# Squares of the next keys' inputs moved from GpSimd to ScalarE in a decoder layer's forgetting attention

**Profiler page.** How to read it: one execution, slowest core, us unless ns; L and a number is a source line. 1 busy time by engine, 2 the same in 40 slices (tenths; PEclk the granted TensorE clock), 3 DMA queues, 4 the chain that set the end, 5 groups by cost and what they waited for, 6 DMA issues and landing times.

```text
span 3067.2 us, 43652 instructions; the slowest of 8 cores (3037.3 to 3067.2 us)
## 1 busy us (share of the span) xinstructions
PE 2680.7 (87%) x13806; PEld 1052.0 (34%) x14072; DVE 1321.6 (43%) x1586; ACT 1736.0 (57%) x2341; POOL 506.5 (17%) x286
## 2 busy tenths in 40 slices
PE   4899989999999999999999999999754697988997
PEld 1344434333333333333333323232211243433443
DVE  5544123544435344453545555554345424343332
ACT  2433376665657556565666666666755663655521
POOL 4641022211112112121122222221000000000000
PEclk9999999999989899998999999999977699999998
DMA  8730224222233335344232010110231334334353
GB/s 263 234 122 30 69 90 130 67 78 51 72 81 82 83 56 97 81 100 83 47 65 79 28 56 31 53 45 12 83 106 60 117 100 152 107 117 138 106 173 119
DMA packets 187432, 280.64 MB, mean 91 GB/s; under 512 B 58832, under 2 KB 99024, under 8 KB 186320
## 3 DMA queue, kind: packets, MB, share of 16 engines
q1 hardware_dynamic: 162128, 215.44, 22.8%
q0 software_dynamic: 3488, 29.89, 5.6%
q10 hardware_dynamic: 21600, 32.52, 3.0%
HBM read 265.74 MB, written 55.05 MB: 105 GB/s over the span
## 4 chain that ended last, share of the span: by engine, by line
PE 68%; ACT 9%; DVE 9%; issue 8%; DMA 3%; POOL 2%; ACTq 0%; DVEq 0%; SPq 0%; POOLq 0%
PE psall L801 13%; PE psall L780 9%; PE psall L841 7%; PE psall L869 6%; PE psall L1579 4%; PE psall L647 4%; PE psall L1554 4%; PE psall L1565 3%; ACT arena L990 3%; DMA arena<-xT 2%; PE psall L710 2%; PE psall L831 2%; PE psall L654 2%; POOL arena L1385 1%; PE psall L837 1%
## 5 line engine op out<-in xcount | busy, mean ns | idle before, releaser
L990 ACT ACTIVATE arena<-psall 128x1024 bf16<-128x1024 f32 x960 | 918.0, 1025 | 336.0 <-PE psall L780 332.8
L801 PE MATMUL psall<-arena 128*128 128x512 bf16 (+2 forms) x1995 | 620.7, 389 | 61.6 <-DVE arena L1348 25.5
L780 PE MATMUL psall<-arena 64*128 64x512 bf16 (+3 forms) x2112 | 418.9, 391 | 77.1 <-ACT arena L990 55.9
L1405 POOL TENSOR_TENSOR arena<-arena 128x4096 bf16<-128x4096 f32 x30 | 210.4, 7015 | 533.2 <-DMA arena<-xT 533.2
L780 PEld LDWEIGHTS psall<-arena 64*128 64x128 bf16 x2112 | 109.4, 93 | 512.2 <-issue 504.5
L841 PE MATMUL psall<-arena 128*128 128x512 bf16 x932 | 257.2, 425 | 2.8 <-issue 1.9
L801 PEld LDWEIGHTS psall<-arena 128*128 128x128 bf16 x2112 | 146.2, 99 | 293.8 <-issue 241.0
L869 PE MATMUL psall<-arena 128*128 128x512 bf16 x931 | 232.9, 395 | 5.0 <-issue 4.4
L1554 PE MATMUL psall<-arena 128*128 128x512 bf16 x687 | 174.2, 396 | 28.0 <-DMA arena<-Wg_b 13.8
L1420 POOL CAST arena<-arena 128x512 bf16<-128x512 f32 x120 | 68.7, 615 | 673.8 <-DVE arena L1310 417.8
L647 PE MATMUL psall<-arena 128*128 128x512 bf16 (+1 forms) x784 | 176.5, 382 | 1.4 <-issue 0.4
(11 more groups left out here) (175 smaller groups left out, 3420.2 us busy)
## 6 DMA issues: line engine op xcount, KB each, us to landing
arena<-xT SPq DMA_DIRECT2D x42, 2048.0 KB, 8.6
arena<-Wg_b SPq DMA_DIRECT2D x88, 256.0 KB, 2.7
arena<-Wu_b SPq DMA_DIRECT2D x88, 256.0 KB, 2.7
arena<-Wd_b SPq DMA_DIRECT2D x176, 128.0 KB, 2.2
arena<-w SPq DMA_DIRECT2D x4, 2048.0 KB, 15.7
D_s<-arena ACTq DMA_DIRECT2D x16, 512.0 KB, 2.7
arena<-x_own SPq DMA_DIRECT2D x16, 512.0 KB, 7.6
out<-arena POOLq DMA_DIRECT2D x16, 512.0 KB, 3.0
```

What stands on the lines that cost most here:

```text
L780: mm = e.matmul(S_ps[u % 2][:, 512 * hh + c0:512 * (hh + 1)], KX[s % 2][rows, hp, 128 * kt:128 * (kt + 1)], q, start=True, stop=(s >= 2))
L801: mm = e.matmul(O_ps[:, 512 * hh + c0:512 * (hh + 1)], VX[s % 2][:, kt, 2 * hp + hh, :], PT[u % 3][:, 512 * hh + c0:512 * (hh + 1)], start ...
L990: e.activation(out=PT[u % 3], in_=S_ps[u % 2], func=AF.Exp).then_inc(a_exp, 1)
L1405: e.tensor_tensor(out=XSQ, in0=XT, in1=XT, op=ALU.mult).then_inc(p_xsq, 1)
```

**Timings so far.**

- time, median of 3 runs: 3120.77 us (3066.77 to 3179.73)
- the profiled execution's own time: 3068.99 us
- its span, slowest core (all cores 3037.3 to 3067.2): 3067.2 us
- TensorE (PE) busy: 2680.7 us, 87%
- ScalarE (ACT) busy: 1736.0 us, 57%
- VectorE (DVE) busy: 1321.6 us, 43%
- GpSimd (POOL) busy: 506.5 us, 17%
- chain that ended last: PE 68%, ACT 9%, DVE 9%, issue 8%, POOL 2%

**Computes.**

```python
def rmsnorm(x, g):
    xf = x.astype(jnp.float32)
    y = xf * lax.rsqrt(jnp.mean(xf * xf, axis=-1, keepdims=True) + RMS_EPS)
    return (y * g.astype(jnp.float32)).astype(x.dtype)
...
h = rmsnorm(x, g_mix_pre[layer])
proj = h @ w_in[layer]
fq, fk, fv, fgate, dq, dk, dv = jnp.split(proj, split_points, axis=-1)
log_f = jax.nn.log_sigmoid((fgate + b_f[layer]).astype(jnp.float32))
...
# forgetting attention: causal softmax with a decay, 8 heads of 64, 16384 positions
s = jnp.einsum('bhqd,bhkd->bhqk', qi, k).astype(jnp.float32) * scale
s = s + ci[..., :, None] - c[..., None, :]
p = jax.nn.softmax(s, axis=-1)
o = jnp.einsum('bhqk,bhkd->bhqd', p.astype(v.dtype), v)
```

**Change tried.** The single GpSimd instruction that squares a block of 128 x 4096 values is gone. ScalarE squares the same block in eight instructions of 128 x 512, one at each of eight successive units, behind the exponential of that unit. For the blocks after the first these units begin 16 units behind the preceding block's `St`. The last of the eight signals TensorE, as the GpSimd instruction did; the waits for the input and for the buffer of the squares stand in front of the first.

```diff
+        squares_at = {}
+        for b in range(NB):
+            u = unit_of["St", 0, 0] - 14 if b == 0 else unit_of["St", b - 1, 0] + 16
+            assert u + 8 <= unit_of["St", b, 0]
+            for kc in range(8):
+                squares_at[u + kc] = b, kc
...
                 if k == "St":
-                    e.wait_ge(p_xsq, b + 1)
+                    e.wait_ge(a_xsq, b + 1)
...
+                if u in squares_at:
+                    b, kc = squares_at[u]
+                    if kc == 0:
+                        e.wait_ge(d_x, 16 * (b + 1))
+                        if b >= 1:
+                            e.wait_ge(t_st, b)
+                    ins = e.activation(out=XSQ[:, kc, :], in_=XT[:, kc, :], func=AF.Square)
+                    if kc == 7:
+                        ins.then_inc(a_xsq, 1)
...
         def pool_forgetting(e):
             wait_own(e)
 
-            def squares(b):
-                e.wait_ge(d_x, 16 * (b + 1))
-                if b >= 1:
-                    e.wait_ge(t_st, b)
-                e.tensor_tensor(out=XSQ, in0=XT, in1=XT, op=ALU.mult).then_inc(p_xsq, 1)
-
...
-            squares(0)
             for b in range(NB):
                 normed(b)
-                if b + 1 < NB:
-                    squares(b + 1)
                 filled(b)
```

More of the change, by code:

```diff
@@ L266, in build_program @@
                                                  sem("d_otd"))
-        d_x, p_xsq, t_st, a_ln, a_rstd, v_ht, p_ht = (sem("d_x"), sem("p_xsq"), sem("t_st"), sem("a_ln"),
+        d_x, a_xsq, t_st, a_ln, a_rstd, v_ht, p_ht = (sem("d_x"), sem("a_xsq"), sem("t_st"), sem("a_ln"),
                                                       sem("a_rstd"), sem("v_ht"), sem("p_ht"))
```

**Estimate beforehand.** It took TensorE and ScalarE as level in plain attention units, with ScalarE waiting only at projections. Unhidden squares of 27 us (later slots) and 16 us (earlier) gave about 43 us on 3069 us; forecast 3120 us, range 3070 to 3185.

**After the run.** Change in run time: +0.93%.

The changed kernel took 3101.49 us in the median of 5 runs (3089.74 to 3287.72), the kernel before 3120.77 us. Their ratio is 1.0093, 95% interval 1.0059 to 1.0127: the change made the kernel 0.9% slower, some 28 us. In the profiled execution the span of the slowest core went from 3067.2 to 3090.9 us.

A forecast was written before the change was run, and what follows sets the result against it.

The forecast's parts named there:

- The removal is worth nothing: GpSimd's 30 squaring instructions, 210.4 us in sum, lie off the path, so dropping them gains almost nothing.
- A square costs 0.53 us of ScalarE: On ScalarE, each of 240 added 512-column squares takes 0.53 us of its queue, about 127 us in sum.
- Of eight squares three are hidden and five cost 1.9 us per block, 27 us in the later slots: Later slots: some three squares hide beside projections; five stay, 5 x 0.53 - 2 x 0.4 = 1.9 us, times 14.
- a lead of 0.4 us: Units beside projections: ScalarE gains an estimated 0.4 us there, which shortens each gap; subtracted twice per block.
- 1 us per block in the earlier slots, 16 us: Earlier slots: dilated batches hide more of the squares, leaving about 1 us times 16, so 16 us.
- The late input as a way to a slower kernel: ScalarE's squares wait for late input and nothing is hidden: 127 us more, 3195 us; slower had chance 0.25.
- The sum and the figure: Whole kernel: about 43 us, 1.4%, expected on the profiled 3069 us; 3120 us forecast, with earlier runs between 3067 and 3180.

**Why the prediction was right in its mechanism and wrong in its size and its figure.**

**The main cause.** The change makes the kernel 0.9% slower (28 us) mainly because the squares stand between the exponentials of ScalarE's queue, at units where TensorE has nothing but the score and value matmuls to do. TensorE's waits for the exponential rose from 61.9 to 81.7 us in the mean of the cores. With the same squares moved beside projections they were 69.9 us and the kernel 0.36% slower in place of 0.93%; with no squares at all 59.9 us, and the time that of before (0.9998). A smaller second cause is that the input of some squares lands late and ScalarE stands still: 8.6 us a core, of which about 5 us reach TensorE as waits; in the time it does not show clearly.

**Which steps failed.** Two. The figure was not laid on the base from which its sum was read: 3120 us forecast no change against the 3120.77 us of before, where the sum said 43 us more and 28 us more were measured. And the count of squares that stay unhidden was too high: five of eight, 1.9 us a block, where about two showed, 1.0 us a block. Both are taken up below.

**The removal is worth nothing: right.** The prediction argued that GpSimd's 210 us lay on no path, since it only waited for the input and was done 27 us before its next work. With the squares on neither engine the ratio is 0.9998 (0.9969 to 1.0028). VectorE's busy time in the last thirteen of the thirty blocks was 340.8 us on one core of before and 340.7 us without GpSimd's squares, so it didn't run quicker there. In the fourteen blocks ahead of them it did, by 2.6 us in the mean of the cores (405.2 to 402.6): a scan of VectorE that takes 1.20 us lasted up to 6.13 us when it came during a square of GpSimd, and ended 1.07 us behind it. The Trainium skill, "SBUF — State Buffer", section "SBUF: two separate sides", says that VectorE and GpSimd share one pair of ports, which an instruction holds as a lock, and only for some of VectorE's forms; the trace agrees, with the scan held and a copy from PSUM beside the same square at its usual 0.69 us. The time shows that nothing waited for these scans long enough to matter.

**A square costs 0.53 us of ScalarE: right.** The trace after shows 1.44 us for an exponential with a square against 0.92 without, so 0.52. The square itself takes 0.63 us, and the next instruction began 0.52 to 0.54 us after it. The Trainium skill, "ScalarE: Activation LUTs", section "What ACT_TABLE_LOAD costs", states that activations back to back overlap by about 93 ns; these rows agree, with 0.09 to 0.11 us. Squares of a constant tile, tried in their place, did not overlap so.

**Of eight squares three are hidden and five cost 1.9 us per block, 27 us in the later slots: mis-sized.** About two of eight show. In one block of the later slots, three squares in a row beside a run of 16 projection matmuls (3.63 us) were free, and ScalarE still idled 1.49 us after them. Only one square that lengthened an existing wait from 1.85 to 2.36 us, and one wait of 0.50 us in the gap behind the next projection, cost anything: 1.0 us for a block. Over the last thirteen blocks TensorE's waits rose by 13.5 us (29.7 to 43.2), and their time by 14.7 us (676.4 to 691.1, median of the cores). The two agree better than they should: TensorE's waits for VectorE fell by 2 us (6.9 to 4.9), and some of the time is the granted clock. On cores with 0.97 in that stretch it took 678 to 681 us before and 687 to 691 us after, about 10 us more. The prediction gave ScalarE a lead of 0.4 us behind a projection. In the block above, four squares of 0.52 us stood behind the second projection and 0.50 us of them showed, so by my estimate the lead there was about 1.6 us.

**1 us per block in the earlier slots, 16 us: not borne out as time.** TensorE's waits there rose by 7.9 us (26.2 to 34.1), but the median time of those 14 blocks didn't rise (897.4 to 896.6 us). The mean granted clock of that stretch, as a share of the full 2.4 GHz, lay between 0.93 and 0.95 on the cores of before and between 0.92 and 0.96 after. After the change, the cores at 0.92 and 0.93 took 922 and 916 us, and one at 0.96 took 883. So these microseconds can't be read from the medians. On cores with 0.95 in both traces the stretch took 888 us before (one core) and 896 to 899 us after (three), which is in line with the waits, at half of the 16 us.

**The late input as a way to a slower kernel: real, but small.** The prediction named it only for the worst case. ScalarE waited for the input 4.1 to 14.9 us on each core. Begun four units later, the same row of squares left 0.1 us of that on average, TensorE waited 5.3 us less, and the ratio was 1.0060 (1.0039 to 1.0081). The intervals overlap with that of the changed kernel. With the squares beside projections, beginning later took the late input away and 5.2 us of TensorE's waits with it, but the ratio stayed (1.0036 and 1.0039). So the late input is shown by the waits; what it costs in time is not shown.

**The sum and the figure.** The terms added up to 43 us, 1.4%; measured were 28 us, 0.9%. But the figure given, 3120 us, was not the sum laid on one base: 43 us on the profiled 3069 us are 3112, and the 3120 were then chosen with an eye on runs of up to 3180 us. That number is level with the 3120.77 us of before, and so says that nothing changes, against its own argument. This last step was plainly wrong: the difference should have been laid on the base on which the terms were read. That the measured median of 3101.49 us lies inside the range of 3070 to 3185 us is no merit of the sum, for the range holds no change at all as well as a loss of 2%.

**What stays open.** With the squares beside projections and no late input, TensorE waited only 2.8 us more than before, yet the kernel was 0.39% slower (0.15 to 0.63), some 12 us. Some 3 to 4 us of that come from one run of seven, which took 3099.94 us. In the profiled execution six of eight cores took 683 us for the last thirteen blocks, the other two 674; without any squares it was 673 to 679. The step goes with the granted clock: the six show 0.97 in that stretch (0.965 before rounding) and the two 0.98, and the kernel before took 678 to 681 us on its cores at 0.97 and 670 to 675 us on those at 0.98. Whether the squares bring the lower clock about wasn't settled. Nor are all of the 28 us traced: TensorE's waits for the exponential make up about 20 of them, and its waits for VectorE in the slots fell by 5 us (28.5 to 23.7).

**What to carry to other kernels.**

Free time of an engine as a share of the span (ScalarE had 43%) says little; here four fifths of the added 127 us were hidden and the rest still cost 0.9%. Count the time it has between two things that another engine waits for. Work moved into such a queue is best put where the waiting engine has long work of its own (here the projections), and behind the landing of its data with some room, since an in-order engine that waits for a load holds back everything behind it. And a forecast difference is laid on the same base as the rows from which it was read.

**What the runs showed of the hardware.**

VectorE's scan of 8 x 512 values, 1.20 us by itself, lasted up to 6.13 us when it came during a 7.01 us GpSimd instruction that squares one tile into another, and always ended 1.07 to 1.08 us after that instruction; a copy from PSUM beside the same instruction kept its 0.69 us.

A row of squares of a constant tile on 64 partitions did not overlap with the exponentials around it: 1.69 us for the pair in place of 1.44, though each square took the same 0.63 us. In the changed kernel's trace the earlier slots' fourteen blocks took from 883 us on a core with a granted clock of 0.96 to 922 us on one with 0.92; these 39 us are more than the whole effect of the change.
